# Moving the second layer's query weights to buffers of their own and making five of its eight heads' queries inside the expert stage

**Profiler page.** One profiled execution on the slowest core, in us unless ns is written; L12 is line 12 of the kernel. 1 busy time (PEld: TensorE's weight loads), 2 busy tenths in 40 slices (PEclk: granted clock), 3 DMA queues, 4 the chain that ended last, 5 costly groups with the idle time before them and its releaser, 6 DMA issues.

```text
span 3216.4 us, 29763 instructions
## 1 busy us (share of the span) xinstructions
PE 2659.2 (83%) x9660; PEld 1506.0 (47%) x9660; DVE 1963.3 (61%) x4719; ACT 735.7 (23%) x1759; POOL 1768.6 (55%) x1631
## 2 busy tenths in 40 slices
PE   8888887899799999899888888976768677777777
PEld 5557453355455433355445444756556422222223
DVE  1335556877565565567888873555854566666653
ACT  2221213233121211233322122321221122221221
POOL 1003657777677675667756564003210577777775
PEclk9999999999899999899999998987888899999999
DMA  7335999999999999999988886310012799999998
GB/s 302 130 138 196 357 340 329 356 358 355 383 381 407 408 410 412 404 338 359 340 291 291 286 290 265 118 40 1 1 71 93 247 391 408 405 406 376 407 405 332
DMA packets 244822, 951.05 MB, mean 296 GB/s; under 512 B 28544, under 2 KB 28992, under 8 KB 228672
## 3 DMA queue, kind: packets, MB, share of 16 engines
q0 software_dynamic: 223472, 809.16, 66.4%
q1 hardware_dynamic: 21200, 140.01, 11.4%
HBM read 947.91 MB, written 1.15 MB: 295 GB/s over the span
## 4 chain that ended last, share of the span: by engine, by line
PE 49%; POOL 17%; DVE 14%; issue 9%; DMA 7%; ACT 4%; SPq 0%; DVEq 0%; ACTq 0%; POOLq 0%
PE bank L1271 21%; POOL big L1089 17%; DMA big<-in_peer_v_dram,big 6%; PE bank L966 5%; PE bank L1488 4%; PE bank L384 4%; PE bank L511 3%; DVE big L1201 2%; PE bank L898 2%; ACT big L1237 1%; PE bank L2115 1%; PE bank L1727 1%; DVE big L1816 1%; PE bank L1740 1%; PE bank L1963 1%
## 5 line engine op out<-in xcount | busy, mean ns | idle before, releaser
L1271 PE MATMUL bank<-big 128*128 128x512 f32 x3072 | 1471.0, 616 | 332.8 <-ACT big L1237 170.7
L1201 DVE SCALAR_TENSOR_TENSOR big<-big 128x1024 f32<-128x1024 f32 x768 | 935.5, 1222 | 445.1 <-DMA big<-in_peer_u_dram,big 436.4
L1089 POOL DMA_INDIRECT big<-in_peer_u_dram,big x768 | 839.9, 1094 | 513.9 <-issue 223.8
L1271 PEld LDWEIGHTS bank<-big 128*128 128x128 f32 x3072 | 554.0, 193 | 1098.8 <-issue 682.1
L1089 POOL DMA_INDIRECT big<-in_peer_v_dram,big x768 | 842.5, 1097 | 399.4 <-PE bank L1271 208.6
L1237 ACT ACTIVATE big<-fix,big 128x128 f32<-128x128 f32 x768 | 265.8, 394 | 435.6 <-PE bank L1271 356.6
L1914 POOL TENSOR_TENSOR big<-big 128x512 f32<-128x512 f32 x20 | 31.4, 1571 | 297.4 <-ACT big L1772 251.0
L384 PE MATMUL bank<-big,cs 128*2 128x256 f32 x768 | 178.4, 387 | 17.1 <-DMA big<-in_wstream_dram 12.2
L966 PE MATMUL bank<-big 128*128 128x256 f32 x768 | 173.0, 385 | 1.8 <-ACT big L2156 1.1
L966 PEld LDWEIGHTS bank<-big 128*128 128x128 f32 x768 | 148.0, 194 | 29.6 <-issue 10.2
L1488 PE MATMUL bank<-big 128*128 128x256 f32 x640 | 148.0, 386 | 5.8 <-ACT big L1563 5.8
(11 more groups left out here) (330 smaller groups left out, 2801.8 us busy)
## 6 DMA issues: line engine op xcount, KB each, us to landing
big<-in_wstream_dram SPq DMA_DIRECT2D x124, 1024.0 KB, 8.0
big<-in_peer_u_dram,big POOLq DMA_INDIRECT x768, 6.6
big<-in_peer_v_dram,big POOLq DMA_INDIRECT x768, 6.6
big<-mods_scratch POOLq DMA_DIRECT2D x7, 512.0 KB, 5.1
big<-mods_scratch SPq DMA_DIRECT2D x5, 512.0 KB, 16.5
big<-in_c_dn_dram SPq DMA_DIRECT2D x1, 1216.0 KB, 12.2
R<-in_ctx_in_dram SPq DMA_DIRECT2D x1, 1024.0 KB, 9.5
R<-in_x_dram SPq DMA_DIRECT2D x1, 1024.0 KB, 7.8
```

The costliest lines, as they stand in the source:

```text
L1089: nc.gpsimd.indirect_dma_start(ring[:, m % RING, :], None, tab(l, which), bass.IndirectOffsetOnAxis(idx[:, g % 4, k:k + 1], 0)).then_inc(l ...
L1201: nc.vector.scalar_tensor_tensor(out=uring[:, m % RING, :], in0=uring[:, m % RING, :], scalar=1.0, in1=hts[t // 2 if l == 0 else 0][:, t % ...
L1271: last = nc.tensor.matmul(yb[half][:, :], diag[:, m % DIAG, :], vring[:, m % RING, half * 512:(half + 1) * 512], start=(h == 0 and k_ == 0 ...
```

**Starting point.**

- median of 3 runs: 3209.52 us (3209.27 to 3215.7)
- the profiled execution's own time: 3218.27 us
- its span, first to last instruction: 3216.4 us
- mean granted clock of TensorE: 0.946
- busy over the span: PE, DVE, POOL, ACT: 83%, 61%, 55%, 23%
- the chain that ended last: PE, POOL, DVE, issue, DMA: 49%, 17%, 14%, 9%, 7%

**Reference program.**

```python
def block(tb):                       # tb: 128 tokens x 1024, normed and modulated
    qh = (tb @ wq).reshape(128, 8, 2, 128)            # queries of 8 heads, 2 sides
    s1 = einsum('thd,kd->thk', qh[:, :, 0], k1)       # scores against 128 keys, each side
    s2 = einsum('thd,kd->thk', qh[:, :, 1], k2)
    v1, i1 = top_k(s1, 16)
    v2, i2 = top_k(s2, 16)
    cand = v1[..., :, None] + v2[..., None, :]        # 256 pairs
    sc, j = top_k(cand, 16)
    e = index of the pair (i1 * 128 + i2) at j        # 16 of 16384 experts
    gate = softmax(sc)
    act = gelu(einsum('thkd,td->thk', u_tab[e], tb))
    return einsum('thk,thkd->td', gate * act, v_tab[e])
x = x + gate2 * block(rms(x) * (1 + scale2) + shift2)
```

**Change tried.** The fourth group of loads, H, ends with the output projection's weights. The eight query pieces get a feed of their own, Q, with six slots behind the delta network's constants, outside both rings; the first six loads are issued right behind those of the output projection and wait for nothing more. Gathers into the u ring wait, at their first use of a slot, for the normed tokens; those into the v ring for the last uses of the output projection's four pieces. Three heads' queries are made ahead of the expert steps. The other five, ten blocks of 128 columns, are interleaved with the first step: at the rate of the new `weave` calls all ten stand in TensorE's program among the first eight of the sixteen turns of step 0, in which it has no v tile to add.

```diff
--- before.py
+++ after.py
@@ -211,6 +211,7 @@
         f_ld = [sem(f"front_weights_landed{i}") for i in range(8)]
         g_ld = [sem(f"side_weights_landed{i}") for i in range(2)]
         h_ld = [sem(f"dn_weights_landed{i}") for i in range(4)]
+        q_ld = [sem(f"last_queries_landed{i}") for i in range(6)]
         bcs_ld = [sem("context_vectors_landed"), sem("latent_vectors_landed")]
         g2_ld = sem("context_gate_landed")
         ab_ld = [sem(f"ada_bias_landed{i}") for i in range(4)]
@@ -338,7 +339,10 @@
         run = lambda a, n: [a + i for i in range(n)]
         F = Feed(front_slots, f_ld, ada(0, 0, 8) + [W_EVIN + i for i in (6, 7, 0, 1, 2, 3, 4, 5)] + ada(0, 8, 20) + run(W_EVOUT, 4) + run(W_WQ[0], 8))
         GF = Feed(side_slots, g_ld, ada(0, 20, 24) + [W_EVIN + i for i in (6, 7, 0, 1, 2, 3, 4, 5)] + run(W_EVOUT, 4) + run(W_WQ[0], 8) + ada(1, 0, 24) + run(W_DNIN + 4, 8))
-        H = Feed(dn_slots, h_ld, run(W_DNIN, 16) + run(W_DNOUT, 4) + run(W_WQ[1], 8))
+        H = Feed(dn_slots, h_ld, run(W_DNIN, 16) + run(W_DNOUT, 4))
+        AT_LAST = AT_CDN + PART_W["dn"]
+        last_slots = [big[:, AT_LAST + i * 2048:AT_LAST + (i + 1) * 2048].rearrange("p (k c) -> p k c", k=KD) for i in range(6)]
+        Q = Feed(last_slots, q_ld, run(W_WQ[1], 8))
         gate2s = {(0, 0): gate2c, (0, 1): gate2x, (1, 1): gate2l}
         gate2_ld = {(0, 0): (g2_ld, 16), (0, 1): (bcs_ld[1], 64), (1, 1): (bc_ld, 64)}
 
@@ -346,7 +350,7 @@
 
             if l == 0:
                 return F.used[32 + 4 * which + i]
-            return H.used[24 + i]
+            return H.used[16 + i] if which else (xn_ready.sem, xn_ready.made)
 
         def tile_list(l):
             return range(NT)
@@ -2270,13 +2274,12 @@
             for i in range(2):
                 ox.dq[i].drain(pe)
                 ox.sc[i].drain(pe)
-            for c in range(8):
-                for _ in pe_wq(1, 1, H, hTl, (c,)):
+            for c in range(3):
+                for _ in pe_wq(1, 1, Q, hTl, (c,)):
                     pass
                 if c < 2:
                     pe_keyscores(1, c)
-            for _ in pe_peer(1):
-                pass
+            weave(pe_peer(1), pe_wq(1, 1, Q, hTl, range(3, 8)), 4 * RATE)
 
         @block.scalar
         def _(act):
@@ -2291,10 +2294,9 @@
                 pass
             act_odd_out()
             act_norm_last()
-            for _ in act_wq(1, 1, range(8)):
+            for _ in act_wq(1, 1, range(3)):
                 pass
-            for _ in act_peer(1):
-                pass
+            weave(act_peer(1), act_wq(1, 1, range(3, 8)), 4 * RATE)
 
         @block.vector
         def _(dve):
@@ -2314,8 +2316,7 @@
             dve_odd_out(dv)
             dve_odd_residual(dv)
             dve_norm_last(dv)
-            for _ in dve_peer(dv, 1):
-                pass
+            weave(dve_peer(dv, 1), no_work((4,) * 10), 4 * RATE)
 
         @block.gpsimd
         def _(pool):
@@ -2389,6 +2390,8 @@
                     for done in mark["dn_done"]:
                         sp.wait_ge(*done)
                 H.load(sp, wstream, j)
+            for j in range(len(Q.order)):
+                Q.load(sp, wstream, j)
 
             sp.wait_ge(r_ready.sem, r_ready.made)
             sp.dma_start(out[0].rearrange("(t p) d -> p t d", p=P), R[:, CTX_TILES:NT, :]).then_inc(out_st, 16)
```

**Effect.** Run time went down by 0.87%.

| | before | changed |
|---|---|---|
| median | 3215.97 us (3204.53 to 3241.33, 18 runs) | 3188.66 us (3174.8 to 3198.64, 18 runs) |
| ratio, 95% interval | | 0.9913 (0.9898 to 0.9928), 28 us less by the ratio, 27.3 us between the medians |
| span of the profiled execution | 3216.4 us | 3196.8 us |

The account below looks back on a forecast made before the run. The prediction took the second expert stage's steady part as bound by gathers on the DMA engines, 1.29 us each. An earlier start saves 21.5 to 33 us, likeliest 28: 3209.5 - 28 = 3181.5 us, range 3173 to 3191.

Parts of the forecast that it names:

- Nothing is removed; the waits in front of the steps are: Second expert stage: the change removes no work; the first gather, held by query pieces in the ring, starts 21.5 us earlier.
- First gather 21.5 us earlier, first v tile 23.3 us earlier: Start of second expert stage: first gather at about 2483.2 not 2504.66, first v tile added at about 2527 not 2550.32.
- its lower end: Of the summed saving for the whole kernel, 21.5 us off, the same size as the first gather's earlier start.
- its upper end of 33 us: Of the summed saving for the whole kernel, between 21.5 and 33 us off, likeliest 28.
- 29 gathers out at about 2530 us, a lead of 30 us: Early second expert stage: the 29 gathers formerly issued by 2560 are out at about 2530, at 1.5 to 2 us each.
- the fourth head's key scores: Second expert stage: VectorE waits a few us for these behind the ten query blocks; taken as covered.
- The v ring's eight slots hardly stop the gathers: Start of second expert stage: the v ring holds eight, so TensorE's late start hardly stops the gathers.
- From there both run at 1.29 us a gather and the lead stays to the end: Second expert stage after about 2530: both kernels issue a gather every 1.29 us, keeping the 30 us lead.
- Bound by the DMA engines at 1.29 us a gather: Steady part of second expert stage: gathers set the pace, DMA engines 1.02 busy at 405 GB/s, 155 gathers in 200 us.

**Why the prediction was right, and where a step of it was not.**

The cause of the gain is that the stream of the expert stage's 512 gathers starts 21.2 us earlier and loses 12.3 us of stops, while the engines that use its tiles keep up. GpSimd issues the gathers one behind the other: in the kernel before it is idle for no more than 0.32 us between any two from the seventh to the 496th, in the changed kernel from the first on. Before, the stage began with two waits in series. GpSimd waited for query weights lying in the ring of eight slots that its gathers of table v fill (the v ring), first until 39.8 us after the first query matmul and then three times more (4.61, 3.93 and 4.73 us). And the third head's key scores stood behind all eight query pieces, so VectorE stopped after its third u tile, 13 of the 16 reads that a step needs before its weights exist came after the queries, and TensorE was idle 25.30 us. In the changed kernel these reads run under the queries; from the first query matmul the first v tile moves from 85.5 to 63.1 us, just early enough for a full v ring not to stop the gathers, and 30 gathers are out by then and not 21.

Both parts of the change are needed. With the weights moved and the gathers released, but all queries in front, the kernel took 3214.96 us (ratio 0.9991, 0.997 to 1.0012): eleven gathers, then 28.89 us of waiting for VectorE. With the queries interleaved but the weights left in the ring it took 3216.11 us (0.9993, 0.9973 to 1.0013). Together: 0.9913 (0.9898 to 0.9928).

Point by point:

- *Nothing is removed; the waits in front of the steps are.* Right: instruction counts are the same, 29763, and the busy times of TensorE differ by 0.4 us.
- *First gather 21.5 us earlier, first v tile 23.3 us earlier.* Measured 21.2 and 22.4 us from the first query matmul. The sum took these 21.5 us as its lower end and named no source for its upper end of 33 us. Start and stops of the gathers together gave 33.5 us in the traces, so the upper end is what the change is worth before collisions (below). Whether the end needs all of the earlier start is open. With the gathers of the changed kernel started 7.5 us later it took 3190.26 us instead of 3188.03 us, only 2.2 us more, but the executions scatter over 33 us, and in the trace the stream was 7.4 us later once the collisions are taken off. With VectorE's reads halved, so that executions scatter less, the same delay cost 2.8 us (3171.31 to 3174.11); there a stop of 4.25 us at the full v ring, which the kernel with full reads does not have, fell away in exchange.
- *29 gathers out at about 2530 us, a lead of 30 us.* Gather 32 went out at 2528.32 us; the lead there was 35.3 us, somewhat more than forecast. VectorE did wait, 8.68 us before 2524.59 us, but not first for the fourth head's key scores, as forecast: it waited for the gelu of the first step, which ScalarE runs behind its copies of the last query blocks; the key scores then cost it another 0.73 us. No gather was held by either wait.
- *The v ring's eight slots hardly stop the gathers.* Right in the real kernel, where the ninth gather of a v tile went out 3.2 us after the first v tile had been used; with halved reads they filled the ring and stopped for 4.25 us, which cut a lead of 33.6 us to 29.
- *From there both run at 1.29 us a gather and the lead stays to the end.* This step failed. The changed kernel's profiled stream took 1.54 us a gather from gather 32 to 96 (98.7 us for 64), the one before 1.34, and the lead fell from 35.3 to 22.2 us and to 17.0 us at the last gather. A gather that starts while VectorE reads a u tile waits for that read: 0.94 us became up to 1.98. Such collisions, summed as the excess of every gather over 0.94 us, took 49.3 us from gather 32 on and 31.1 us before, 18.2 more, and the lead lost 18.3. Over all 512 gathers it was 56.8 and 40.4 us. The excess differs by execution, 29 to 64 us over six traces with full reads. With VectorE's reads halved it was 16.0 us before and 16.1 us changed, the lead stayed within 0.4 us for over 400 gathers, and the change was worth 28.2 us (3199.50 to 3171.31). Whether the change itself brings more collisions is not shown: its three traces with full reads, one of them with the later start, have 52 to 64 us and the three of the other kernels 29 to 42 us, but those three executions are each the longest of their set. *Bound by the DMA engines at 1.29 us a gather* is right only in the even stretches, where both kernels issued one in 1.29 or 1.30 us; how close the two limits lie shows with halved reads, where gathers were issued every 1.27 us and their landings fell behind, from 8.4 to 16.1 us after the issue.

That the forecast of 28 us off meets the 27.3 to 28 us measured is in part luck. The prediction put the lead at 30 us and let nothing of it be lost; without collisions it was 33.5 us, and collisions took 5 to 6 us of it between the medians (an estimate, 33.5 less 28). The two profiled executions of the changed kernel, each the longest of its set, lost 16.4 and 11.4 us to them. The predicted time of 3181.5 us was 7 us low, 6.5 of them since it started from three executions with a median of 3209.52 us and eighteen gave 3215.97 us.

The Trainium skill, page SBUF — State Buffer, section Who interferes with whom, says that a VectorE instruction with two SBUF inputs contends with a GpSimd instruction that reads SBUF. The traces agree, if a gather that takes its row numbers from SBUF counts as one: the reads of u tiles have two SBUF inputs, and all 90 gathers of over 1.3 us in the traces of the kernel before and the changed one started inside one and ended about 0.80 us after it.

What stays open: why the two phases of GpSimd and VectorE lock together at some steps and not at others. The runs show that it happens and what it costs, and not what starts or ends it. Open is also how much of the earlier start the changed kernel could give up.

**What to carry to other kernels.**

When a pipeline's start is held by two waits in series, price them together: here releasing either one alone gave nothing clear of the scatter and releasing both gave 28 us. Find the engine that is never idle in the steady part (here GpSimd, with 0.30 us between its gathers) and add up its late start and its stops; then find what must be used in time for its rings not to fill (here 16 reads by VectorE, and key scores ahead of the third) and let that run under the work in front. Starting the transfers more than 3 us earlier still would only have filled the v ring sooner (an estimate from the 3.2 us by which the ninth v gather missed a stop). A lead won at the start is kept only as far as the steady pace is really even, so number the transfers and follow the lead by number, not by clock.

**What the runs showed of the hardware.**

- A gather issue on GpSimd takes 0.94 us alone, with 0.30 us to the next. Started during VectorE's 1.22 us multiply of two SBUF operands, it ended 0.80 us after that instruction, up to 1.98 us in all. Halving the multiply took the kernel before from 3218.84 to 3199.50 us; the changed kernel's executions, 3174.8 to 3198.64 us with full reads, then lay between 3169.0 and 3173.17 us.
- With the reads halved the DMA engines moved 409 GB/s over 200 us on gathers of 4 KB rows, against 403 GB/s with full reads. That is 1.28 us for the 512 KB of a gather. Issues every 1.27 us were too many for them: the median time from issue to landing rose from 8.4 us to 16.1 us in 480 us of the changed kernel, where with full reads it stayed between 5.9 and 7.9 us.
- TensorE's first four v matmuls took 3.64 us after 25.30 us idle, nearly double, as at 1.2 GHz; the stretch from 2550.3 to 2554 us had a mean granted clock of 0.54, and that from 2554 to 2560 us one of 1.00. With the queries running up to them they took 1.95 us in a stretch at 1.00, which is 2.4 GHz.
